# Mixing bias spread over partitions by matmuls of three bf16 parts, and two v tiles scaled ahead of the last conv group's first tap

## The diff under test

The two broadcasting DMAs to bsT (late_loads_1) go. In their place one DMA of 4 KB brings b_s as two rows of 512, at the start, into the first two partitions of bias2, which is free until bias2_ops. GpSimd builds sel, a 2 x 128 selector of ones and zeros, with one memset and two affine_selects ahead of its third weight issue. VectorE splits the rows in three bf16 parts by three copies and two subtractions; the parts and the selector lie in vn_bf, unused until then. TensorE adds three matmuls (2 rows to 128 partitions, 512 columns) into one more bank of the rotation, and ScalarE copies the bank to bsT. Apart from that, in the last conv group of block 0, ScalarE scales v tiles 0 and 1 ahead of the scaling copy that starts the convolution (fc), and tiles 2 and 3 behind it; before, all four came behind it.

```diff
--- before.py
+++ after.py
@@ -266,6 +266,9 @@
     vn_bf = [A(f"vn_bf{i}", [128, 512], BF16) for i in range(4)]
     vn_s = A("vn_s", [64, 512], BF16)
     vnS = A("vnS", [64, 512], F32)
+    sel = vn_bf[3][0:2, 0:128]
+    bs_sb = bias2[0:2, :, :].rearrange("p j t -> p (j t)")
+    bs_p = [vn_bf[q][0:2, :] for q in range(3)]
     yT0_off = (A.off + 63) // 64 * 64
     yT0 = A("yT0", [128, 8, 512], BF16)
     NTMP = 9
@@ -508,7 +511,7 @@
 
     ga = {}
 
-    def A1(B, j):
+    def A1(B, j, mid=None):
         N, NP = B.N, B.NP
         bH = mm_proj(B, 4 * j)
         t1, t1r = ntmp()
@@ -535,6 +538,8 @@
             if B.smp:
                 ii = e.activation(out=s4(c1[:, NP:N]), in_=ssamp[j][:, :, 2:6], func=AF.Copy, scale=cw(j, 2))
             return ii
+        if mid is not None:
+            mid()
         op("act", fc, r=sw + ["pv"], w=[c1r])
 
         def tap(e, o, a, tp):
@@ -584,9 +589,11 @@
 
     vlate = []
 
-    def V2():
-        while vlate:
-            vlate.pop(0)()
+    def V2(q0=0, q1=4):
+        for f in vlate:
+            f(q0, q1)
+        if q1 == 4:
+            vlate.clear()
 
     def V_group(B, kind, grp, mid):
         P, n = grp[0][1], len(grp)
@@ -624,8 +631,8 @@
             mid()
         op("dve", lambda e: e.scalar_tensor_tensor(out=nm, in0=mv[:, 0:n, 0], scalar=-1.0, in1=rs,
                                                    op0=ALU.mult, op1=ALU.mult), r=[sres], w=[sres])
-        def scale_v():
-            for q, (ti, _) in enumerate(grp):
+        def scale_v(q0, q1):
+            for q, (ti, _) in list(enumerate(grp))[q0:q1]:
                 bk = bks[q]
                 if kind == "p":
                     op("act", lambda e, bk=bk, ti=ti, q=q: e.activation(
@@ -871,6 +878,7 @@
         prep_load(B0, i, buf=i, q="pool")
     op("pool", lambda e: e.memset(mhalf[:], -0.5), w=["mhalf"])
     cnt["xa"] = 0
+    load("sp", bs_sb, bs_l[:, :], "bias2")
     load("sp", st_sb[:].rearrange("p j s r -> p (j s r)"), stT[:, :], "st_sb")
     load("sp", wsb_f[:], wsB[:, :], "wsb")
     wada_dma(2, 0)
@@ -879,6 +887,11 @@
     op("pool", lambda e: e.affine_select(out=ident[:], in_=ident[:], compare_op=ALU.not_equal,
                                          fill=1.0, base=0, pattern=[[-1, 128]], channel_multiplier=1),
        r=["ident"], w=["ident"])
+    op("pool", lambda e: e.memset(sel, 1.0), w=[("vn", 3)])
+    op("pool", lambda e: e.affine_select(out=sel, in_=sel, compare_op=ALU.is_ge, fill=0.0, base=0,
+                                         pattern=[[1, 128]], channel_multiplier=-64), r=[("vn", 3)], w=[("vn", 3)])
+    op("pool", lambda e: e.affine_select(out=sel, in_=sel, compare_op=ALU.is_ge, fill=0.0, base=63,
+                                         pattern=[[-1, 128]], channel_multiplier=64), r=[("vn", 3)], w=[("vn", 3)])
     for i, n in ((0, 2), (2, 2), (4, 3)):
         winh_dma(0, i, n)
     wada_dma(3, 2)
@@ -889,6 +902,20 @@
         if i > 0:
             prep2(B0, i - 1, "dve" if i % 2 else "act")
     prep2(B0, 3, "act")
+    for q in range(3):
+        op("dve", lambda e, q=q: e.tensor_copy(out=bs_p[q], in_=bs_sb), r=["bias2"], w=[("vn", q)])
+        if q < 2:
+            op("dve", lambda e, q=q: e.tensor_tensor(out=bs_sb, in0=bs_sb, in1=bs_p[q], op=ALU.subtract),
+               r=["bias2", ("vn", q)], w=["bias2"])
+    bkb = nbank()
+
+    def fb(pe):
+        for q in range(3):
+            ii = pe.matmul(bkb.t[:, :], lhsT=sel, rhs=bs_p[q], start=(q == 0), stop=(q == 2))
+        return ii
+    op("pe", fb, r=[("vn", 3)] + [("vn", q) for q in range(3)], w=[bkb.res])
+    op("act", lambda e: e.copy(out=bsT[:].rearrange("p j t -> p (j t)"), in_=bkb.t[:, :]),
+       r=[bkb.res], w=[("bsT", 0), ("bsT", 1)])
     for i, n in ((0, 2), (2, 2), (4, 3)):
         winh_dma(1, i, n)
     for i in range(7, 12):
@@ -940,11 +967,6 @@
     for k in range(8):
         S.alias(("yT", 0, k), [("xa", 2), ("xa", 3)])
 
-    def late_loads_1(g):
-        for half in range(2):
-            load("sp", bsT[64 * half:64 * half + 64, :, :].rearrange("p j t -> p (j t)"),
-                 bs_l[half].partition_broadcast(64), ("bsT", half), g)
-
     def late_loads_2(g):
         load("sp", gate_p[:], bada_g.partition_broadcast(128), "bg_p", g)
         load("sp", gf_bc[:], g_final.partition_broadcast(128), "gf_bc", g)
@@ -995,9 +1017,9 @@
             if not late:
                 if j < 2:
                     nxp(prep_load, j + 2)
-            A1(B, j)
+            A1(B, j, (lambda: V2(0, 2)) if b == 0 and j == 3 else None)
             if b == 0 and j == 3:
-                V2()
+                V2(2, 4)
             if not late:
                 nxp(prep_sq, j + 1)
             elif j == 3 and b == 1:
@@ -1013,8 +1035,6 @@
                     C_s2(*cq[0])
             if not late:
                 nxp(prep_xn, j + 1)
-            if b == 0 and j == 0:
-                late_loads_1([("spadB", 0)])
             if b == 1 and j == 0:
                 wblk_ops()
             if j == 2 and b > 1:
```

## The program it belongs to

```python
h = rms_norm(x, g_norm) * (1 + scale) + shift      # scale, shift, gate: silu(c) @ w_ada + b_ada
h_a, b_a, c_a, z_a, u_b, v_b, z_b = jnp.split(h @ w_in, splits, axis=-1)   # 512 columns each
# group A: gated causal convolution of width 3
s = c_a * h_a
y_a = b_a * conv3(s, conv_w) * silu(z_a)
# group B: per head h (8 of 64) and chunk of 128 positions
v_n = layer_norm(v_b, g_v, b_v)
mix = einsum("hts,bnshd->bnthd", tril(w_s), v_n) + b_s.T[None, None, :, :, None]
y_b = u_b * mix * silu(z_b)
out = rms_norm(x + gate * (concat([y_a, y_b]) @ w_out), g_final)
```

## Where the time went without the edit

| | before |
|---|---|
| median of 3 runs (lowest to highest) | 339.34 us (338.82 to 340.24) |
| profiled execution: its own time | 339.12 us |
| its span, slowest core (all cores) | 337.3 us (334.1 to 337.3) |
| PE / DVE / ACT / POOL busy | 284.2 / 187.7 / 114.1 / 110.7 us |
| mean granted TensorE clock | 0.966 to 0.973 |

### Profiler output for the unedited kernel

How to read it: one execution, slowest core, us unless ns; L and a number is a source line. 1 busy time by engine, 2 the same in 40 slices (tenths; PEclk the granted TensorE clock), 3 DMA queues, 4 the chain that set the end, 5 groups by cost and what they waited for, 6 DMA issues and landing times.

```text
span 337.3 us, 5476 instructions; the slowest of 8 cores (334.1 to 337.3 us)
## 1 busy us (share of the span) xinstructions
PE 284.2 (84%) x1696; PEld 147.6 (44%) x1720; DVE 187.7 (56%) x350; ACT 114.1 (34%) x206; POOL 110.7 (33%) x161
## 2 busy tenths in 40 slices
PE   0325539999899999998989999999999999999840
PEld 0222214444454444443445454445555557766420
DVE  0321015445564454277887857658864666668982
ACT  2611013206552234311824245543216242232320
POOL 7294055214523531141224435121432112223210
PEclk9999858999999999999999999999999999999995
DMA  6999999999999992339327444212670102426223
GB/s 136 209 174 168 156 162 155 169 173 256 206 234 223 173 141 57 103 82 247 127 103 211 110 172 149 64 54 76 121 249 3 31 2 106 143 69 208 86 108 126
DMA packets 23148, 46.72 MB, mean 139 GB/s; under 512 B 10960, under 2 KB 11344, under 8 KB 22096
## 3 DMA queue, kind: packets, MB, share of 16 engines
q0 software_dynamic: 6624, 21.24, 35.0%
q1 hardware_dynamic: 16496, 25.14, 25.4%
HBM read 51.02 MB, written 8.85 MB: 178 GB/s over the span
## 4 chain that ended last, share of the span: by engine, by line
PE 42%; DMA 29%; DVE 12%; issue 7%; ACT 3%; POOL 3%; SPq 1%; DVEq 1%; POOLq 0%; ACTq 0%
PE pb L486 26%; DMA win_bf<-win_l 12%; DMA wada<-wada_l 11%; PE pb L713 8%; PE pb L601 4%; DVE ob L811 3%; DMA xa<-x_p 2%; DMA xc<-x_p 2%; DVE tmp L541 2%; DVE st L616 1%; PE pb L823 1%; ACT tmp L534 1%; POOL xa L314 1%; DVE ob L729 1%; DVE ob L730 1%
## 5 line engine op out<-in xcount | busy, mean ns | idle before, releaser
L486 PE MATMUL pb<-hT,win_bf 128*128 128x512 bf16 (+3 forms) x672 | 125.1, 341 | 2.0 <-DMA win_bf<-win_l 1.4
L486 PEld LDWEIGHTS pb<-hT,win_bf 128*128 128x128 bf16 x680 | 66.0, 98 | 57.5 <-issue 2.7
L713 PE MATMUL pb<-wout_bf,yT 128*128 128x512 bf16 (+1 forms) x246 | 56.6, 379 | 3.4 <-POOL yT L685 1.2
L486 PE MATMUL pb<-hT,wh 128*128 128x512 bf16 (+3 forms) x277 | 54.0, 356 | 4.7 <-ACT hT L428 3.6
L560 POOL TENSOR_TENSOR yT<-tmp,tmp 128x512 bf16<-128x512 f32 (+3 forms) x20 | 23.3, 1164 | 61.0 <-DVE tmp L555 32.3
L486 PEld LDWEIGHTS pb<-hT,wh 128*128 128x128 bf16 x280 | 27.8, 100 | 29.7 <-issue 9.8
L685 POOL TENSOR_TENSOR yT<-tmp,tmp 128x512 bf16<-128x512 f32 (+3 forms) x20 | 22.0, 1098 | 51.5 <-DVE tmp L675 27.6
L541 DVE SCALAR_TENSOR_TENSOR tmp<-spad,pv,tmp 128x512 f32<-128x512 f32 (+2 forms) x40 | 26.2, 656 | 20.7 <-ACT tmp L534 13.5
L713 PEld LDWEIGHTS pb<-wout_bf,yT 128*128 128x128 bf16 (+1 forms) x256 | 23.9, 98 | 29.9 <-issue 2.9
L601 PE MATMUL pb<-wv_bf,hT 128*128 128x512 bf16 (+1 forms) x133 | 29.6, 379 | 0.2
L742 ACT ACTIVATE junk<-ob 128x1024 bf16<-128x1024 f32 (+1 forms) x16 | 16.9, 1053 | 38.0 <-DVE ob L732 37.9
(11 more groups left out here) (88 smaller groups left out, 252.9 us busy)
## 6 DMA issues: line engine op xcount, KB each, us to landing
y_p<-ob SPq DMA_DIRECT2D x15, 512.0 KB, 3.0
xc<-x_p SPq DMA_DIRECT2D x14, 512.0 KB, 6.9
wada<-wada_l POOLq DMA_DIRECT2D x6, 1024.0 KB, 35.4
xa<-x_p POOLq DMA_DIRECT2D x10, 512.0 KB, 39.1
win_bf<-win_l POOLq DMA_DIRECT2D x17, 256.0 KB, 42.7
xa<-x_p SPq DMA_DIRECT2D x8, 512.0 KB, 5.2
wout_bf<-wout_l POOLq DMA_DIRECT2D x2, 1024.0 KB, 57.7
wh<-winh_l POOLq DMA_DIRECT2D x4, 256.0 KB, 26.9
```

The source lines that it names most:

```text
L486: ii = pe.matmul(bk.t[:, 0:B.N], lhsT=wsl(m, k), rhs=hT[B.h][:, k, 0:B.N], start=(k == 0), stop=(k == 7))
L713: ii = pe.matmul(bk.t[R, :], lhsT=yT[B.y][:, k, ti * 128:ti * 128 + P], rhs=wout_bf[:, n, k, :], start=(k == 0), stop=(k == 7))
```

## Timing with the edit

Change in run time: -0.36%.

| | before | with the change |
|---|---|---|
| median of 12 runs (lowest to highest) | 339.67 us (338.82 to 340.90) | 338.38 us (337.81 to 339.12) |
| ratio, 95% interval | | 0.9964 (0.9951 to 0.9977) |
| profiled execution: its own time | 339.12 us | 339.0 us |
| its span, slowest core (all cores) | 337.3 us (334.1 to 337.3) | 337.4 us (332.9 to 337.4) |
| PE / DVE / ACT / POOL busy | 284.2 / 187.7 / 114.1 / 110.7 us | 289.6 / 191.1 / 114.4 / 111.5 us |

The change made the kernel 0.36% faster, 1.2 to 1.3 us. All ratios, and the medians of the experiments, leave out executions in which cores of a die showed a lower granted clock and took several per cent longer. The two profiled executions alone would not show it, since they took 339.12 and 339.0 us: which core is slowest, and by how much, differs from one execution to the next by more than the gain.

The account below looks back on a forecast made before the run. In block 0 the prediction saw two limits, a nearly always busy TensorE and weights streaming through full DMA engines until about 130 us. Earlier weights gave 339.3 - 1.3 = 338.0 us, bank waits adding nothing; range 336.9 to 339.3.

Parts of the forecast that it names:

- What the broadcast load costs: Block 0, before the last weights: the load takes 1.3 us of all DMA engines; without it weights land about 1.3 us earlier.
- these two bank waits: Block 0, slowest core: waits of 0.4 and 0.3 us close, but TensorE only comes sooner to the weight it awaits.
- it resumes 1.3 us earlier: Near 90 us, slowest core: TensorE resumes with the earlier weights, 1.3 us sooner, where the waits would allow 2.1.
- Core 3: Nearly as slow a core: it gains its weight wait and the bank waits, 0.6 + 0.7 = 1.3 us.
- The additions: Early issues and near 20 us: three GpSimd operations near 0.3 us each and the bias work lie in slack.
- the gain was carried to the end: Behind 100 us: TensorE is full and carries the gain to the end.

## Looking back

### Why the prediction was right

The forecast was 338.0 us, 1.3 us under before, most likely within half a per cent. Measured were 338.38 us and a ratio of 0.9964 (0.9951 to 0.9977), 1.2 us. The main cause: two DMAs that repeated the bias rows over all partitions ran on the same DMA engines as the last weights of the stream and ahead of them. Without them the weight queue had moved its first 15 MB at 85.1 us and not at 86.3 us (mean of the eight cores, from the packets of the two traces), 1.2 us sooner. With the two DMAs put back into the changed kernel, into a buffer that nobody reads, the ratio to before was 0.9996 (0.9976 to 1.0016). The new v order was needed beside it, because a second chain of work ends almost at the same time.

- **What the broadcast load costs.** The forecast read 1.3 us of all 16 DMA engines from the queue's share (25.8% of 5 us). Issuing it three times instead of once made the kernel 0.64% slower (0.43 to 0.84%), 2.2 us for two, or 1.1 us each, and the waits for weights grew from 0.94 to 2.84 us (mean of the cores). On that chip the weight queue reached 15 MB at 83.2 us without the load, at 84.1 us with one and at 86.1 us with three, 0.9 to 1.0 us each. This term was right in mechanism and close in size. The Trainium skill, "DMA: Bandwidth & Descriptors", section "Issuing engines are not separate DMA queues", says that queues of different issuers use the same 16 DMA engines and interleave. The trace agrees: with the triple load the weight queue moved 0.51 MB in 5 us on core 5, against 0.79 MB with the single one.
- **The v order brings nothing alone.** TensorE waited 0.7 us near 80 us for two PSUM banks that ScalarE frees by scaling v tiles. The forecast said that closing these two bank waits only takes TensorE sooner to what it waits for next. With the v order alone the bank waits were gone and the time stayed (ratio 0.9998, 0.9978 to 1.0018). The outcome was right, the reason only in part: not only the weights but also xn, the normalised input of the next block's tiles, caught TensorE.
- **The step that failed: "it resumes 1.3 us earlier" by the load's removal alone.** It took the weights for the only thing that comes last near 90 us. With the bias change but the old v order, the weight waits fell to 0.16 us, but TensorE waited 1.0 us for xn of tiles 2 and 3, and the time was 0.9997 of before (0.9975 to 1.0018). That chain starts with TensorE's own transposes near 88 us and runs over ScalarE's copy and squares, GpSimd's powers and VectorE's xn. It moves if TensorE reaches those transposes sooner, which the v order achieves by closing 0.7 us of bank waits, or if the squares no longer stand behind the copy. With the bias change, the old v order and the squares moved ahead of the copy, the kernel was at 0.9947 (0.9926 to 0.9967) with both bank waits still in place.
- **How the two parts fit together.** The stretch from the first v matmul of block 0 to that of block 1 shows it core by core. With the squares in their old place, the old v order gave no core less than 54.6 us, whether the load was there or not: core 4 took 54.6 us before, with its 1.4 us of weight wait, and seven cores took 54.6 us with the bias change alone. With the new v order the shortest was 53.8 us. With the load in place two cores reached it in one kernel and four in another, and the others waited for weights and took up to 58.1 and 56.3 us; without it six reached it, and four in a second execution, and no core took over 54.5 and 55.1 us. So the 1.3 us of the forecast came from two terms that need each other, not from one that stands alone, and its size was partly luck: the v order, booked at nothing, happened to shorten the other chain. The times by themselves do not prove this, since their intervals leave room for two small gains that simply add up (0.25% and 0.22% at the most).
- **Core 3.** The forecast let core 3 win its weight wait and its bank waits. In the profiled execution its bank waits were gone and its weight wait was 1.3 us, longer than the 0.6 before. What a core waits for weights varies from core to core and from execution to execution: 0 to 2.3 us among the cores of the kernel before, 0 to 1.3 and 0 to 2.3 us in two executions of the changed one, with means of 0.24 and 0.75 us. So a sum for one core was no safe ground, though the medians bore it out.
- **The additions cost nothing that can be seen.** As forecast, GpSimd's three operations delayed the issues by 1.0 us at 6 us, and the bias work filled idle time of TensorE and VectorE near 20 us. The second group of adaLN matmuls started at 27.2 us, as before. On the one chip that ran both ways of the bias, the first v matmul came at 63.4 us with the additions (two kernels) and at 63.3 and 63.6 us without them (mean of the cores); in the first pair of traces it came at 65.3 against 65.0 us. From the first v matmul of block 1 to the end the kernel took 215.6 us before and with the change, so the gain was carried to the end. The granted clock from 65 to 120 us was 1.00 on all cores in both, so the clock has no part in it.

What stays open: the times of the kernel with only one part of the change have intervals of 0.4%. Moving the squares ahead in the kernel before, with the load in place, gave 0.9984 (0.9963 to 1.0004), and its trace showed only 0.34 us of weight waits; how much of the 0.53% of the kernel with bias change and early squares is theirs is known only to within those intervals, which just overlap.

### What to carry to other kernels

While weights stream through full DMA engines, a constant repeated over 128 partitions by DMA was paid for here in weights that landed later (1.1 us a pair of such DMAs): load the distinct rows once, early, and spread them with an engine that is idle. Before the landing of a transfer is booked as a gain, list every chain that feeds TensorE in that stretch, its own work included, and see which ends next; here it ended within some tenths of a microsecond. And where cores wait differently in every execution, read waits as a mean over all cores, and times as medians of many runs.

### What the runs showed of the hardware

A VectorE operation on 2 partitions took as long as one on 128. The first row is the subtraction on the two bias rows, the second the product of a conv group, both on core 4 with the change, 512 f32 a partition:

```profile
20.00 0.68 DVE L908 TENSOR_TENSOR bias<-bias,vn_bf 2x512 f32<-2x512 f32 x1
...
77.29 0.68 DVE L526 TENSOR_TENSOR spad<-pb,tmp 128x512 f32<-128x512 f32 x1
```

The two are not alike in all but the partitions: the product reads one of its inputs from a PSUM bank, and no run has the same operation at both heights. The five operations on two rows took VectorE from 19.50 to 22.64 us, 3.1 us, in a stretch in which it had little else to do.
